# Row pitches of 2080, 1120 and 1056 bytes for the activations of a one-core transformer kernel's projections

## The chip, the cores and the metric

The kernel runs on one core of a Trainium2 chip. The metric is the device time of one execution in microseconds (us), lower is better. Before the change three runs gave 2004.85, 2007.46 and 2011.32 us, so the median is 2007.46 us. SBUF is the on-chip memory of 128 partitions, PSUM the accumulator memory behind TensorE. PE is TensorE, DVE is VectorE, ACT is ScalarE, POOL is GpSimd and SP is SyncE.

## What is computed

Two small networks run one after the other on 256 tokens of width 1024, at batch 1, all in float32. The first has two blocks with 256 context tokens beside the 256 latent ones: neighbourhood attention with spatial gating and then retention, each followed by a convolutional feed-forward layer. The second puts 16 learnt tokens ahead of the 256, and has an mLSTM with an RG-LRU branch and then differential attention, each followed by a squared-ReLU MLP. Cut to the parts that matter here, which are the products of activations with large weights:

```python
h_lat @ w_in                                  # hybrid and retention input projections, 256 or 512 tokens
a = dwconv3(h @ w_in, conv_w, conv_b)         # ffn: D_MODEL 1024 -> 2 * 2816
gate, up = jnp.split(a, 2, axis=-1)
(jax.nn.silu(gate) * up) @ w_out              # ffn: 2816 -> 1024
proj = hn @ w_in                              # mLSTM / RG-LRU, 272 tokens
y @ w_out
a = jax.nn.relu(hn @ w1); (a * a) @ w2        # mlp: 1024 -> 4096 -> 1024, 272 or 256 tokens
```

## The kernel before

Everything stays in SBUF feature-major: a partition holds a feature, a row along the partition holds the tokens of one chunk of 128 features. There are three token counts: T1 = 512 (context and latent), SEQ = 256, and T2 = 272 (16 learnt tokens and 256).

A product in float32 is split in three. Weights stream in by DMA in slots of 2048 columns into two buffers `w_raw`; ScalarE rounds a slot to the high part `w_hi` (line 387), VectorE subtracts to get the low part `w_lo` (line 397). Activations are kept as a high and a low part too: `H_hi`/`H_lo` for the inputs of projections, `R_hi`/`R_lo` for the input of retention, `F_hi`/`F_lo` for the hidden layer of the ffn and the mlp. `project()` then issues, for every chunk k of the contraction and every output tile c, three matmuls into one PSUM tile: high by high, high by low, low by high. In most projections the weights are the stationary operand (128 by 128) and the activation row is the moving one (lines 462, 463, 464). In those of kind "tok" (`hyb_v0`, `hyb_v1`, `ret_v`) it is the other way: 128 tokens of an activation row are loaded as the stationary operand, and 256 weights move (lines 457, 458, 459). The loads (LDWEIGHTS) of one matmul run beside the stream of the matmul before it.

All projections are in the list `PROJ`, K chunks by C tiles by n slots each. They hold 11280 of the 13373 matmuls. The engines' programs are written out in the order of the network, with waits on semaphores between them; attention, retention and mLSTM steps are slipped between the matmuls of a projection as "fills".

Where the rows stand in SBUF is written by hand. `at(name, shape, offset)` places a tensor at `base + offset` with `base = 4224`, which is 128 modulo 256. The weight parts start at `base` plus 16 KB and 32 KB, and a tile of them is 512 bytes wide, so that each stationary tile of weights starts at 128 modulo 256. The activations are placed thus:

- `Hhi512`/`Hlo512`, and `Fhi512`/`Flo512`: 2048 bytes a row, all rows at 128 modulo 256.
- `Rhi`/`Rlo`: 2048 bytes a row, all rows at 192 modulo 256.
- `Hhi256`/`Hlo256` and `Fhi256`/`Flo256` (the ffn of the second block): 1024 bytes a row, all rows at 192.
- `Hhi272`/`Hlo272`, `Fhi272`/`Flo272`, `ABhi`/`ABlo`: ROW = 288 elements, 1152 bytes a row; rows of even k at 192, of odd k at 64. The last mlp and the output projection of the differential attention use these rows too, with 256 tokens of them.

```python
H_hi = {T1: at("Hhi512", [P, DC, T1], h0, F32R), SEQ: at("Hhi256", [P, DC, SEQ], h0 + 64, F32R),
        T2: at("Hhi272", [P, 16, ROW], h0 + 64, F32R)}
R_hi, R_lo = at("Rhi", [P, DC, T1], h0 + 64, F32R), at("Rlo", [P, DC, T1], h0 + HB + 256 + 64, F32R)
```

```python
pe.matmul(o, w_hi[:, r, w], x_hi(k), start=k == 0, stop=False)
pe.matmul(o, w_hi[:, r, w], x_lo(k), start=False, stop=False)
mm = pe.matmul(o, w_lo[:, r, w], x_hi(k), start=False, stop=k == last)
```

Of the kernel before, what the change touches and what calls it, by code (L numbers as in the profile page):

```python
# [19 lines left out]
F32R = mybir.dt.float32r  # L20
# [4 lines left out]
P = 128  # L25
D = 1024
DC = D // P
SEQ = 256
CTX = 256
META = 16  # L30
T1 = CTX + SEQ
T2 = META + SEQ
# [4 lines left out]
FFH = 11  # L37
MLH = 16
# [133 lines left out]
def stack_kernel(nc, t, out, layers):  # L172
# [3 lines left out]
    with ctx:  # L176
# [3 lines left out]
        def at(name, shape, offset, dt=F32):  # L180
            assert offset + 4 * int(np.prod(shape[1:])) <= 229344 - base, name
            return nc.alloc_sbuf_tensor_at(name, shape, dt, offset=base + offset)

        KB = 1024
# [2 lines left out]
        w_lo = at("w_lo", [P, 2, SLOT], 32 * KB, F32R)  # L187
        X = at("X", [P, DC, T1], 48 * KB)
        HB = 16 * 288 * 4
        ROW = 288  # L190
        h0 = 64 * KB
        c0 = h0 + 2 * HB + 128
        at_const = [c0]
# [1 line left out]
        def const(name, shape):  # L195
# [18 lines left out]
        warm = const("warm", [P, 8])  # L214
        A = (at_const[0] + 255) // 256 * 256

        H_hi = {T1: at("Hhi512", [P, DC, T1], h0, F32R), SEQ: at("Hhi256", [P, DC, SEQ], h0 + 64, F32R),
                T2: at("Hhi272", [P, 16, ROW], h0 + 64, F32R)}
        H_lo = {T1: at("Hlo512", [P, DC, T1], h0 + HB + 256 + 0, F32R), SEQ: at("Hlo256", [P, DC, SEQ], h0 + HB + 256 + 64, F32R),
                T2: at("Hlo272", [P, 16, ROW], h0 + HB + 64, F32R)}  # L220

        R_hi, R_lo = at("Rhi", [P, DC, T1], h0 + 64, F32R), at("Rlo", [P, DC, T1], h0 + HB + 256 + 64, F32R)

        Y = at("Y", [P, DC, T1], A)
        nt0 = A + 60 * KB - 256
# [7 lines left out]
        ada_first = [at(f"ada_first{i}", [P, SLOT], o) for i, o in enumerate(  # L233
            (nt0 + 18 * KB, A + 50 * KB, A, A + 8 * KB, A + 16 * KB, A + 24 * KB, A + 34 * KB, A + 42 * KB))]
        ada_ring = at("ada_ring", [P, 3, SLOT], nt0 + 18 * KB)
        ada_rows = [at("ada_rows0", [P, 2, 256], A + 32 * KB), at("ada_rows1", [P, 1, 256], h0 + 16 * KB + 128)]
        sq2 = at("sq2", [P, 2, T2], A + 85 * KB)
        sq2_acc = at("sq2_acc", [P, T2], A + 88 * KB)
        root2 = at("root2", [P, T2], A + 90 * KB)
# [2 lines left out]
        root4 = at("root4", [P, T2], A + 58 * KB)  # L242
        last = at("last", [P, DC, SEQ], h0)

        F_hi = {T1: at("Fhi512", [P, FFH, T1], A + 16 * KB, F32R), SEQ: at("Fhi256", [P, FFH, SEQ], A + 16 * KB + 64, F32R),
                T2: at("Fhi272", [P, MLH, 288], A + 16 * KB + 64, F32R)}
        F_lo = {T1: at("Flo512", [P, FFH, T1], A + 38 * KB, F32R), SEQ: at("Flo256", [P, FFH, SEQ], A + 38 * KB + 64, F32R),
                T2: at("Flo272", [P, MLH, 288], A + 38 * KB + 64, F32R)}
        cgu = at("cgu", [P, 2, 2, T1], A + 60 * KB)
        sg = at("sg", [P, 2, T1], A + 68 * KB)  # L250
        hid = at("hid", [P, 2, T1], A + 72 * KB)
# [30 lines left out]

        qk = at("qk", [P, 16, ROW], A + 64)
        AB_hi, AB_lo = at("ABhi", [P, 8, ROW], A + 64, F32R), at("ABlo", [P, 8, ROW], A + 64 + 32 * ROW, F32R)
        vF = at("vF", [P, 8, T2], A + 64 + 64 * ROW + 0 * 32 * T2)
        og = at("og", [P, 8, T2], A + 64 + 64 * ROW + 1 * 32 * T2)
        xb = at("xb", [P, 8, T2], A + 64 + 64 * ROW + 2 * 32 * T2)
# [2958 lines left out]
```

## Time and profile before

| | |
|---|---|
| median of 3 runs | 2007.46 us |
| lowest and highest run | 2004.85 and 2011.32 us |
| span of the profiled execution, first to last instruction | 2007.2 us |
| PE busy | 1910.4 us, 95% |
| weight loads busy | 1700.7 us, 85% |
| DVE busy | 1240.9 us, 62% |
| ACT busy | 920.2 us, 46% |
| POOL busy | 228.9 us, 11% |
| read from HBM | 293.94 MB, 147 GB/s |

The profiled execution has no time of its own in the page beside its span; the span is 0.3 us below the median of the runs. The profile is of one execution. PE's busy time is that of matmuls whose ends are modelled and which overlap: a matmul's mean duration is longer than the distance from its start to the start of the next. How fast PE goes is read from the starts. The trace gives, for each group of instructions, their number and the first and last start.

### The profile page before, as it was taken

The numbers are of one execution on the slowest core, as the hardware profiler recorded it, in microseconds if no ns is written. First come the engines' busy times: TensorE is split into PE (matmuls) and PEld (weight loads), VectorE is DVE, ScalarE is ACT, GpSimd is POOL, SyncE is SP. The second block draws the span as 40 slices with busy tenths as digits, with TensorE's granted clock in tenths as the row PEclk, the third lists the DMA queues.
The fourth block names the chain that finished last, engine by engine and source line by source line (L and its number), as shares of the span: only waits on it lengthen the run. The fifth ranks groups of instructions, "written<-read, shape, count | busy, mean of one in ns | idle before, by whom it ended". The sixth has DMA issues, their size and how long they took to land.

```text
span 2007.2 us, 33468 instructions
## 1 busy us (share of the span) xinstructions
PE 1910.4 (95%) x13373; PEld 1700.7 (85%) x13373; DVE 1240.9 (62%) x1853; ACT 920.2 (46%) x1441; POOL 228.9 (11%) x179
## 2 busy tenths in 40 slices
PE   5999989999999899999989998999999999989998
PEld 3776757778888589998889998998899999879997
DVE  5455365543564646677576767666875557787564
ACT  5344353322332522177464654357554444655353
POOL 2000104430452000032000000000000010000001
PEclk9999989999999999999999999999999999999999
DMA  9611465433223433222445553532345453225553
GB/s 389 235 63 64 168 231 189 162 118 108 105 72 106 168 129 112 97 85 84 168 164 175 190 178 126 187 127 85 132 174 178 169 182 133 95 95 177 187 182 126
DMA packets 43951, 296.79 MB, mean 148 GB/s; under 512 B 4976, under 2 KB 6128, under 8 KB 11696
## 3 DMA queue, kind: packets, MB, share of 16 engines
q1 hardware_dynamic: 36576, 247.48, 35.6%
q10 hardware_dynamic: 6048, 42.50, 5.9%
q0 software_dynamic: 1200, 5.02, 0.7%
q8 instruction: 91, 1.49, 0.3%
q14 instruction: 36, 0.29, 0.0%
HBM read 293.94 MB, written 1.05 MB: 147 GB/s over the span
## 4 chain that ended last, share of the span: by engine, by line
PE 82%; DVE 10%; ACT 4%; DMA 2%; issue 2%; POOL 1%; DVEq 0%; ACTq 0%; SPq 0%; POOLq 0%
PE acc L462 23%; PE acc L463 22%; PE acc L464 22%; DVE w_lo L397 2%; PE acc L457 2%; PE acc L459 2%; PE acc L458 2%; PE wk L555 2%; PE wk L1733 1%; ACT w_hi L387 1%; PE acc L1722 1%; DMA ada_ring<-in_w_ada 1%; PE wk L1462 1%; PE acc L1483 1%; PE wk L1470 1%
## 5 line engine op out<-in xcount | busy, mean ns | idle before, releaser
L397 DVE TENSOR_TENSOR w_lo<-w_raw,w_hi 128x1024 fp32r<-128x1024 f32 (+2 forms) x472 | 575.4, 1258 | 181.1 <-ACT w_hi L387 179.6
L462 PE MATMUL acc<-Hhi,w_hi 128*128 128x272 f32 (+2 forms) x2048 | 654.6, 320 | 22.8 <-DVE Hlo L826 7.6
L387 ACT ACTIVATE w_hi<-w_raw 128x1024 fp32r<-128x1024 f32 (+2 forms) x472 | 452.3, 1005 | 429.9 <-PE acc L464 332.9
L463 PE MATMUL acc<-Hlo,w_hi 128*128 128x272 f32 (+2 forms) x2048 | 637.7, 311 | 0.0
L464 PE MATMUL acc<-Hhi,w_lo 128*128 128x272 f32 (+2 forms) x2048 | 636.2, 311 | 0.0
L462 PEld LDWEIGHTS acc<-Hhi,w_hi 128*128 128x128 f32 x2048 | 388.9, 190 | 69.2 <-issue 39.5
L464 PEld LDWEIGHTS acc<-Hhi,w_lo 128*128 128x128 f32 x2048 | 388.0, 189 | 19.7
L463 PEld LDWEIGHTS acc<-Hlo,w_hi 128*128 128x128 f32 x2048 | 388.8, 190 | 18.1
L462 PE MATMUL acc<-Fhi,w_hi 128*128 128x256 f32 (+2 forms) x864 | 263.5, 305 | 3.3 <-DVE w_lo L397 1.8
L463 PE MATMUL acc<-Flo,w_hi 128*128 128x256 f32 (+2 forms) x864 | 263.4, 305 | 0.0
L464 PE MATMUL acc<-Fhi,w_lo 128*128 128x256 f32 (+2 forms) x864 | 262.8, 304 | 0.0
L462 PEld LDWEIGHTS acc<-Fhi,w_hi 128*128 128x128 f32 x864 | 162.6, 188 | 12.2 <-POOL Flo L1152 2.4
L463 PEld LDWEIGHTS acc<-Flo,w_hi 128*128 128x128 f32 x864 | 162.6, 188 | 6.7
L464 PEld LDWEIGHTS acc<-Fhi,w_lo 128*128 128x128 f32 x864 | 162.3, 188 | 6.9
L1108 ACT ACTIVATE cgu<-acc,vec 128x512 f32<-128x512 f32 x44 | 34.2, 779 | 125.6 <-PE acc L464 125.6
L1130 DVE SCALAR_TENSOR_TENSOR cgu<-acc,vec,cgu 128x510 f32<-128x510 f32 x44 | 32.6, 743 | 88.7 <-ACT cgu L1108 88.7
L462 PE MATMUL acc<-Rhi,w_hi 128*128 128x256 f32 (+1 forms) x256 | 84.3, 329 | 2.0 <-DVE Rlo L826 1.8
L464 PE MATMUL acc<-Rhi,w_lo 128*128 128x256 f32 (+1 forms) x256 | 78.8, 308 | 0.0
L463 PE MATMUL acc<-Rlo,w_hi 128*128 128x256 f32 (+1 forms) x256 | 78.8, 308 | 0.0
L457 PE MATMUL acc<-w_hi,Rhi 128*128 128x256 f32 x256 | 72.1, 282 | 0.0
L459 PE MATMUL acc<-w_hi,Rlo 128*128 128x256 f32 x256 | 70.8, 277 | 0.0
L458 PE MATMUL acc<-w_lo,Rhi 128*128 128x256 f32 x256 | 70.8, 276 | 0.0
(415 smaller groups left out, 2662.3 us busy)
## 6 DMA issues: line engine op xcount, KB each, us to landing
w_raw<-in_w_ffn_in SPq DMA_DIRECT2D x44, 1024.0 KB, 4.8
ada_ring<-in_w_ada ACTq DMA_DIRECT2D x40, 1024.0 KB, 5.9
w_raw<-in_w_mlp_in SPq DMA_DIRECT2D x32, 1024.0 KB, 4.9
w_raw<-in_w_mlp_out SPq DMA_DIRECT2D x32, 1024.0 KB, 4.8
w_raw<-in_w_ffn_out SPq DMA_DIRECT2D x32, 704.0 KB, 4.1
ada_first<-in_w_ada SPq DMA_DIRECT2D x8, 1024.0 KB, 20.2
w_raw<-in_w_ret_v SPq DMA_DIRECT2D x8, 1024.0 KB, 4.8
w_raw<-in_w_ret_g SPq DMA_DIRECT2D x8, 1024.0 KB, 4.7
```

The source lines that it names most:

```text
L387: act.activation(w_hi[:, r, a:b], w_raw[:, r, a:b], ACT.Copy).then_inc(hi_done, 1)
L397: dve.tensor_tensor(w_lo[:, r, a:b], w_raw[:, r, a:b], w_hi[:, r, a:b].bitcast(F32), ALU.subtract).then_inc(lo_done, 1)
L457: pe.matmul(o, x_hi(k)[:, toks], w_hi[:, r, w], start=k == 0, stop=False)
L458: pe.matmul(o, x_hi(k)[:, toks], w_lo[:, r, w], start=False, stop=False)
L459: mm = pe.matmul(o, x_lo(k)[:, toks], w_hi[:, r, w], start=False, stop=k == last)
L462: pe.matmul(o, w_hi[:, r, w], x_hi(k), start=k == 0, stop=False)
L463: pe.matmul(o, w_hi[:, r, w], x_lo(k), start=False, stop=False)
L464: mm = pe.matmul(o, w_lo[:, r, w], x_hi(k), start=False, stop=k == last)
L555: mm = pe.matmul(wk[b:b + 32, bank, 0:256], cvec[:, k, 30 - 2 * j:62 - 2 * j], w[:, k * 256:(k + 1) * 256], start=first and k < 4, stop=la ...
L1108: act.activation(cgu[:, r, c, 0:n], acc_tile(p, r, c), ACT.Identity, bias=Vd("conv_b", m + layer * 44), scale=Vd("conv_w", m + (layer * 3 ...
L1130: dve.scalar_tensor_tensor(seqs(o, 1, SEQ), seqs(acc_tile(p, r, c), 0, SEQ - 1), w, seqs(o, 1, SEQ), ALU.mult, ALU.add).then_inc(conv_left, 1)
L1462: mm = pe.matmul(wk[:, 2 * (i % 2) + hd, 0:keys], q_sb[b:b + 64, hp, tt * P:(tt + 1) * P], k_sb[b:b + 64, hp, 0:keys], start=True, stop=True)
```

## The change

All rows get a pitch that is an odd multiple of 32 bytes. `H_hi`, `H_lo`, `R_hi` and `R_lo` at 512 tokens get 520 elements (2080 bytes, 32 modulo 256), the 256-token rows of H and F get 264 elements (1056 bytes, 32 modulo 256), and ROW becomes 280 elements (1120 bytes, 96 modulo 256). The eight rows of a contraction of eight chunks then start at eight different places modulo 256, the multiples of 32. The first row of every tensor stands where it stood. The 512-token F rows, the rows of the hybrid output projection (`SGhi`, `AThi` and their low parts) and of the retention output (`rv_out`) keep their pitch. `qk`, `ABhi` and `ABlo` follow ROW, and the tensors that are placed behind them move down by multiples of 256 bytes. `ada_rows1` is moved out of the way of the longer rows. Only addresses change: each engine gets the same instructions in the same order, with the same shapes and the same waits.

```diff
-        ROW = 288
+        ROW = 280
...
+        def rows(name, n, width, pitch, offset):
+
+            return at(name, [P, n, pitch], offset, F32R)[:, :, 0:width]
+
+        PITCH1, PITCH2 = 520, 264
+        H_hi = {T1: rows("Hhi512", DC, T1, PITCH1, h0), SEQ: rows("Hhi256", DC, SEQ, PITCH2, h0 + 64),
                 T2: at("Hhi272", [P, 16, ROW], h0 + 64, F32R)}
...
+        H_lo = {T1: rows("Hlo512", DC, T1, PITCH1, h0 + HB + 256), SEQ: rows("Hlo256", DC, SEQ, PITCH2, h0 + HB + 256 + 64),
                 T2: at("Hlo272", [P, 16, ROW], h0 + HB + 64, F32R)}
...
-        R_hi, R_lo = at("Rhi", [P, DC, T1], h0 + 64, F32R), at("Rlo", [P, DC, T1], h0 + HB + 256 + 64, F32R)
+        R_hi, R_lo = rows("Rhi", DC, T1, PITCH1, h0 + 64), rows("Rlo", DC, T1, PITCH1, h0 + HB + 256 + 64)
...
-        ada_rows = [at("ada_rows0", [P, 2, 256], A + 32 * KB), at("ada_rows1", [P, 1, 256], h0 + 16 * KB + 128)]
+        ada_rows = [at("ada_rows0", [P, 2, 256], A + 32 * KB), at("ada_rows1", [P, 1, 256], h0 + 17 * KB)]
...
+        F_hi = {T1: at("Fhi512", [P, FFH, T1], A + 16 * KB, F32R), SEQ: rows("Fhi256", FFH, SEQ, PITCH2, A + 16 * KB + 64),
+                T2: at("Fhi272", [P, MLH, ROW], A + 16 * KB + 64, F32R)}
+        F_lo = {T1: at("Flo512", [P, FFH, T1], A + 38 * KB, F32R), SEQ: rows("Flo256", FFH, SEQ, PITCH2, A + 38 * KB + 64),
+                T2: at("Flo272", [P, MLH, ROW], A + 38 * KB + 64, F32R)}
```

## Rows read from the trace of the kernel before

**Rows 1.** The page: busy time by engine, and PE and its clock in 40 slices.
```profile
PE 1910.4 (95%) x13373; PEld 1700.7 (85%) x13373; DVE 1240.9 (62%) x1853; ACT 920.2 (46%) x1441; POOL 228.9 (11%) x179
...
PE   5999989999999899999989998999999999989998
...
PEclk9999989999999999999999999999999999999999
```

**Rows 2.** The page: the chain that ended last, share of the span by engine.
```profile
PE 82%; DVE 10%; ACT 4%; DMA 2%; issue 2%; POOL 1%; DVEq 0%; ACTq 0%; SPq 0%; POOLq 0%
```

**Rows 3.** Matmul groups by form: count, busy us, mean ns; idle before, releaser.
```profile
L462 PE MATMUL acc<-Hhi,w_hi 128*128 128x272 f32 x912 | 273.9, 300 | 11.5 <-DVE Hlo L856 6.2 <-DVE Hlo L2448 3.5 <-ACT IF L2368 0.6
...
L462 PE MATMUL acc<-Hhi,w_hi 128*128 128x512 f32 x480 | 194.0, 404 | 3.1 <-DVE Hlo L826 3.1
...
L462 PE MATMUL acc<-Hhi,w_hi 128*128 128x256 f32 x656 | 186.6, 284 | 8.2 <-DVE Hlo L826 4.5 <-DVE Hlo L856 1.3 <-DVE w_lo L397 1.2
...
L457 PE MATMUL acc<-w_hi,Rhi 128*128 128x256 f32 x256 | 72.1, 282 | 0.0
```

**Rows 4.** Four long stretches: busy us of each engine, clock, DMA.
```profile
core 0: us, PE busy (x) PEld busy (x) DVE busy (x) ACT busy (x) POOL busy (x), PEclk, DMA share, GB/s
484.00:603.50 119.50, 119.50 (x529) 99.01 (x528) 68.36 (x64) 43.14 (x53) 55.27 (x30) 1.00 0.26 89
...
1107.20:1169.30 62.10, 62.10 (x530) 62.10 (x529) 49.05 (x83) 38.10 (x62) 0.00 (x0) 1.00 0.51 176
1612.80:1660.70 47.90, 47.90 (x385) 47.90 (x384) 28.68 (x33) 22.30 (x32) 8.32 (x5) 1.00 0.52 176
1951.00:1995.70 44.70, 44.70 (x386) 44.70 (x385) 20.70 (x24) 20.16 (x30) 8.25 (x5) 1.00 0.38 139
```

**Rows 5.** One line's matmuls, `ffn0_in1`, 512 tokens: first and last start.
```profile
L462 PE MATMUL acc<-Hhi,w_hi x176: 388/389/390, 484.0 to 603.0; 128*128 128x512 f32 x176
```

**Rows 6.** The same of `ret_k`, three slots, 512 tokens, rows at 192.
```profile
L464 PE MATMUL acc<-Rhi,w_lo x48: 391/392/393, 703.3 to 735.6; 128*128 128x512 f32 x48
```

**Rows 7.** The same of `ffn1_in1`, 256 tokens, rows at 192.
```profile
L462 PE MATMUL acc<-Hhi,w_hi x176: 278/279/280, 1107.2 to 1169.0; 128*128 128x256 f32 x176
```

**Rows 8.** The same of `mlp1_out1`, 256 tokens, rows at 192 and 64.
```profile
L462 PE MATMUL acc<-Fhi,w_hi x128: 278/279/280, 1951.0 to 1995.4; 128*128 128x256 f32 x128
```

**Rows 9.** The same of `mlp0_out1`, 272 tokens, rows at 192 and 64.
```profile
L462 PE MATMUL acc<-Fhi,w_hi x128: 283/287/291, 1612.8 to 1660.5; 128*128 128x272 f32 x128
```

**Rows 10.** The same of `ret_v`, one slot: activations stationary at 192, weights moving at 128.
```profile
L457 PE MATMUL acc<-w_hi,Rhi x31: 275/276/286, 758.4 to 768.6; 128*128 128x256 f32 x31
```

**Rows 11.** Timeline of `hyb_v0`, activations stationary at 128, weights moving at 128: start us.
```profile
75.93 0.28 PE L457 MATMUL acc<-w_hi,Hhi 128*128 128x256 f32 x1
...
77.36 0.28 PE L457 MATMUL acc<-w_hi,Hhi 128*128 128x256 f32 x1
```

**Rows 12.** Timeline of `mlp0_out1`, starts of five chunks, first even.
```profile
1630.06 0.29 PE L462 MATMUL acc<-Fhi,w_hi 128*128 128x272 f32 x1
...
1630.44 0.29 PE L462 MATMUL acc<-Fhi,w_hi 128*128 128x272 f32 x1
...
1630.81 0.29 PE L462 MATMUL acc<-Fhi,w_hi 128*128 128x272 f32 x1
...
1631.19 0.28 PE L462 MATMUL acc<-Fhi,w_hi 128*128 128x272 f32 x1
...
1631.56 0.29 PE L462 MATMUL acc<-Fhi,w_hi 128*128 128x272 f32 x1
```

**Rows 13.** Timeline of `mlp1_out1`, starts of three chunks, first even.
```profile
1969.89 0.28 PE L462 MATMUL acc<-Fhi,w_hi 128*128 128x256 f32 x1
...
1970.25 0.28 PE L462 MATMUL acc<-Fhi,w_hi 128*128 128x256 f32 x1
...
1970.59 0.28 PE L462 MATMUL acc<-Fhi,w_hi 128*128 128x256 f32 x1
```

More of the change, by code:

```diff
@@ L215, in stack_kernel @@
         A = (at_const[0] + 255) // 256 * 256
-        H_hi = {T1: at("Hhi512", [P, DC, T1], h0, F32R), SEQ: at("Hhi256", [P, DC, SEQ], h0 + 64, F32R),
+        def rows(name, n, width, pitch, offset):
+            return at(name, [P, n, pitch], offset, F32R)[:, :, 0:width]
+        PITCH1, PITCH2 = 520, 264
+        H_hi = {T1: rows("Hhi512", DC, T1, PITCH1, h0), SEQ: rows("Hhi256", DC, SEQ, PITCH2, h0 + 64),
                 T2: at("Hhi272", [P, 16, ROW], h0 + 64, F32R)}
-        H_lo = {T1: at("Hlo512", [P, DC, T1], h0 + HB + 256 + 0, F32R), SEQ: at("Hlo256", [P, DC, SEQ], h0 + HB + 256 + 64, F32R),
+        H_lo = {T1: rows("Hlo512", DC, T1, PITCH1, h0 + HB + 256), SEQ: rows("Hlo256", DC, SEQ, PITCH2, h0 + HB + 256 + 64),
                 T2: at("Hlo272", [P, 16, ROW], h0 + HB + 64, F32R)}
-        R_hi, R_lo = at("Rhi", [P, DC, T1], h0 + 64, F32R), at("Rlo", [P, DC, T1], h0 + HB + 256 + 64, F32R)
+        R_hi, R_lo = rows("Rhi", DC, T1, PITCH1, h0 + 64), rows("Rlo", DC, T1, PITCH1, h0 + HB + 256 + 64)
         Y = at("Y", [P, DC, T1], A)
@@ L243, in stack_kernel @@
         last = at("last", [P, DC, SEQ], h0)
[L245 to L248, printed above, removed]
+        F_hi = {T1: at("Fhi512", [P, FFH, T1], A + 16 * KB, F32R), SEQ: rows("Fhi256", FFH, SEQ, PITCH2, A + 16 * KB + 64),
+                T2: at("Fhi272", [P, MLH, ROW], A + 16 * KB + 64, F32R)}
+        F_lo = {T1: at("Flo512", [P, FFH, T1], A + 38 * KB, F32R), SEQ: rows("Flo256", FFH, SEQ, PITCH2, A + 38 * KB + 64),
+                T2: at("Flo272", [P, MLH, ROW], A + 38 * KB + 64, F32R)}
         cgu = at("cgu", [P, 2, 2, T1], A + 60 * KB)
```

## The prediction, made before the changed kernel was run

> **What bounds the kernel now.** I read the page first: PE is busy for 95% of the span, at full clock in nearly every slice [rows 1], and the chain that ended last is PE for 82% of it [rows 2]. The groups by form show that matmuls of projections hardly wait: the 912 of one form waited 11.5 us in all [rows 3]. The table of stretches shows PE busy without a break at a granted clock of 1.00, the level of 2.4 GHz, while DVE, ACT and DMA have room [rows 4]. So in these stretches the time is the number of matmuls times the distance between their starts, and nothing that this change does elsewhere can be late. The question is only whether the distance depends on where the rows stand.
>
> It does, and the trace shows how much. A matmul of T columns needs at least T cycles, 106.7 ns for 256, 113.3 for 272 and 213.3 for 512. What the starts show beyond that I call the surcharge. Lines 462, 463 and 464 take turns, so the distance is (last start - first start) / (count - 1) / 3. I write d for the moving row's place minus the stationary tile's place, modulo 256.
>
> - 512 columns, d = 0: (603.0 - 484.0) / 175 / 3 = 226.7 ns, surcharge 13.3 [rows 5].
> - 512 columns, d = +64: (735.6 - 703.3) / 47 / 3 = 229.1 ns, surcharge 15.7 [rows 6].
> - 256 columns, d = +64: (1169.0 - 1107.2) / 175 / 3 = 117.7 ns, surcharge 11.0 [rows 7].
> - 256 columns, d = +64 and -64 by turns: (1995.4 - 1951.0) / 127 / 3 = 116.5 ns, surcharge 9.9 [rows 8].
> - 272 columns, d = +64 and -64 by turns: (1660.5 - 1612.8) / 127 / 3 = 125.2 ns, surcharge 11.9 [rows 9].
> - 256 columns, d = -64 (weights move, activations are loaded): (768.6 - 758.4) / 30 / 3 = 113.3 ns, surcharge 6.7 [rows 10].
> - 256 columns, d = 0, the same way round: (77.36 - 75.93) / 12 = 119.2 ns, surcharge 12.5 [rows 11].
>
> Between the last two only the place differs, and it is worth 5.8 ns in each matmul. The timelines show the same inside one contraction: a chunk of three matmuls takes 0.38, 0.37, 0.38, 0.37 us as the place changes from 192 to 64 [rows 12], and 0.36, 0.34 us at 256 columns [rows 13]. So the distance depends on how the moving stream and the weight load that runs beside it stand to each other, over and above the columns.
>
> On ports the Trainium skill speaks against any effect: SBUF — State Buffer, in the section Who interferes with whom, gives PE one read port for the moving operand and an independent one for LDWEIGHTS, and says that PE never waits on anyone. By that rule alone no address would matter and the time would stay at 2007.5 us. The difference between chunks of one contraction [rows 12, 13] does not agree with it, so I give it only a small chance below.
>
> **The change part by part.** It adds, removes and moves no instruction; it changes places. Of the 11280 matmuls of projections 10176 get new places: all but those of `hyb_out` (192), the first block's ffn outputs (528) and `ret_out` (384). One nanosecond on each is 10.2 us, half a per cent. With the new pitches the moving rows of weights-stationary projections stand at all eight multiples of 32 modulo 256, hence d at all eight values; in `ret_v` and `hyb_v` the stationary tiles do. The trace knows three values of d: 0 (13.3 at 512 columns, 12.5 at 256), +64 (15.7 and 11.0) and -64 (6.7). It has none at 128, and none at an odd multiple of 32. The price of the average place is thus the unknown. Bounds: from below the cheapest row, 6.7 [rows 10]; from above, 12.5 at 256 columns and 15.7 at 512 [rows 11, 6]. The value I take is 10.0 at 256 columns: the pair of opposite places measured 9.9 [rows 8], and the mean of the three single places is (12.5 + 11.0 + 6.7) / 3 = 10.1 [rows 7, 10, 11]. If the price goes up and down once around the circle of 256 bytes, a pair half a circle apart has the same mean as the whole circle.
>
> - 512 columns at d = 0 (`hyb_g`, `hyb_qk0` to 3, `hyb_u`, `ffn0_in0`, `ffn0_in1`): 480 chunk tiles [rows 3], 1440 matmuls. I take the fall that 256 columns have from d = 0 to the mean, 12.5 - 10.0 = 2.5 ns: -3.6 us. Bounds: 13.3 - 6.7 = 6.6 ns, -9.5 us; and 15.7 - 13.3 = 2.4 ns, +3.5 us.
> - 256 columns at d = +64 (`ret_q`, `ret_g`, the second ffn in and out): 192 + 384 + 1056 + 528 = 2160 matmuls, 11.0 - 10.0 = 1.0 ns: -2.2 us. Bounds: -9.3 us (6.7) and +3.2 us (12.5).
> - `ret_k`, 192 matmuls, 15.7 to 10.8 (13.3 less the same 2.5): -0.9 us; bounds -1.7 and 0.
> - `hyb_v0` and 1, 192 matmuls, 12.5 to 10.0: -0.5 us; bounds -1.1 and 0.
> - `ret_v`, 256 chunk tiles [rows 3], 768 matmuls. It stands at the cheapest place of all and loses it: 6.7 to 10.0, +2.5 us; bounds 0 and 768 x 5.8 = +4.5 us.
> - 272 columns: 3696 matmuls (912, 256 and 64 tiles of H, F and AB), and 256 columns on the same rows: the last mlp with 1536 and the attention output with 192. They have two opposite places now and get eight around the same circle. By the argument above: 0. Bounds: 3696 x (11.9 - 6.7) = -19.2 and 1728 x (9.9 - 6.7) = -5.5 us; upwards, to the dearer of the present chunks. Two chunks take 6 x 125.2 = 751 ns and differ by about 6 ns (rows 12 in steps of 10), so the dearer one is 1 ns above the mean for each matmul: +3.7 us; at 256 columns 12.5 - 9.9 = 2.6 ns: +4.5 us.
>
> Sum: -3.6 - 2.2 - 0.9 - 0.5 + 2.5 + 0 = -4.7 us. The span of 2007.2 us becomes 2002.5, and with the 0.3 us by which the median of the runs lies above it 2002.8 us, 0.23% less. A change of less than 0.3%, 6 us, can't be told from none here. All bounds from below together give -46.3 us, all from above +19.4 us.
>
> Other engines: they write the same rows, at starts that stay multiples of 32 bytes. I cost that at nothing: DVE is busy for 49 and ACT for 38 of 62 us in the fullest of the 256-column stretches [rows 4], and the writers of a split weight slot don't touch the moved rows at all. If a DVE write of an activation row became slower, only the first tile of a projection would see it, where the waits on `Hlo` come to 9.7 us in all of the 272-column form [rows 3].
>
> **The rivals.**
>
> Rival A, slower: rows that start at an odd multiple of 32 are dear. Half of all chunks stand there afterwards, none does now: all places of the trace are multiples of 64. The surcharges look like whole steps of 6.7 ns, the time in which a stream passes 64 bytes: 6.7 at d = -64, twice that (13.3) at d = 0. If the moving operand is read in pieces of 64 bytes, a row that starts in the middle of one needs one piece more. Half a step is 3.3 ns on 5088 matmuls, +17.0 us; a whole one is 6.7 ns, +33.9 us. With the sum above this gives 2020 and 2037 us; I take 2020. It decides from 4.7 us / 5088 = 0.9 ns on. For it speaks the size of the steps, against it that nothing in the trace shows reading in such pieces.
>
> Rival B, much faster: what costs time is that the two streams keep the same relation from chunk to chunk. With places that walk on by 32 or 96 bytes the meetings are short, and the unknown values of d are as cheap as -64. With a mean surcharge of 8.4, halfway between 6.7 and 10.0, the terms are 1440 x 4.9 = 7.1, 2160 x 2.6 = 5.6, 192 x 7.3 = 1.4, 192 x 4.1 = 0.8, 3696 x 3.5 = 12.9, 1728 x 1.5 = 2.6, less 768 x 1.7 = 1.3: -29.1 us, 1978 us. For it: the spread of prices shows that 6 ns can be had. Against it: the rows that alternate already are not cheap, 11.9 at 272 columns [rows 9].
>
> Rival C: places don't matter, or the runs of the projections are all at their mean already: 2007.5 us. Rows 12 and 13 speak against it.
>
> **How the numbers follow.** The forecast has 0.43, its own range is 1995 to 2010 us; of this 0.15 lies below 2001.4, 0.26 within 6 us of before and 0.02 above 2013.5. Rival A has 0.28 (0.25 slower, 0.03 within), B 0.24, all faster, C 0.05. So faster by over 0.3% 0.39, within 0.3% 0.34, slower 0.27. The range of 1985 to 2023 us leaves out half of B and the dear third of A, 0.2 together.
>
> **What would show it.** Right: `ffn0_in1` takes about 118.1 instead of 119.5 us for its 528 matmuls, `ffn1_in1` 61.5 instead of 62.1, the mlp stretches stay at 47.9 and 44.7, and `ret_v` gets slower, 113.3 to some 116.7 ns. The distances inside a contraction differ from chunk to chunk with period eight. Rival A: every second chunk is dearer by 10 ns or more in its three matmuls, and the 272-column stretch grows past 49 us. Rival B: the same stretch falls below 46.8 us. Rival C: all distances as before. The forecast is wrong above all if the price at the five unseen places is far from that of the three seen.

## The result and the profile after

| | before | changed |
|---|---|---|
| median | 2007.39 us (4 runs) | 2022.94 us (4 runs) |
| lowest and highest | 2004.85 and 2011.32 us | 2021.99 and 2024.34 us |
| span of the profiled execution | 2007.2 us | 2020.3 us |

The changed kernel is slower: the ratio is 1.0074, with a 95% interval of 1.0061 to 1.0087, or +15.5 us by the medians. The prediction had said 2002.8 us, a fall. The changed kernel's profiled execution took 2022.08 us at a span of 2020.3, so a time lies about 1.8 us above its span. The profiled execution of before was thus one of the slower ones of its kernel, which is why the spans differ by 13.1 us only.

The page of the changed kernel: busy time by engine, PE and its granted clock in 40 slices, and the chain that ended last by engine, as in [rows 1] and [rows 2].

```profile
PE 1928.8 (95%) x13373; PEld 1713.0 (85%) x13373; DVE 1240.3 (61%) x1853; ACT 920.7 (46%) x1441; POOL 229.9 (11%) x179
...
PE   5999989999999899999899998999999999989998
...
PEclk9999989999999899999999999999999999989999
...
PE 84%; DVE 9%; ACT 4%; issue 2%; DMA 1%; POOL 1%; ACTq 0%; DVEq 0%; POOLq 0%
```

The same number of matmuls keeps PE busy for 18.4 us more, DVE and ACT need what they needed, and PE's share of the chain went from 82 to 84%. So the time went into the matmuls. Where, the four long stretches of [rows 4] show. Here are the same projections in the changed kernel, with the window's start and end, then busy time and count for each engine, clock, DMA share and GB/s.

```profile
core 0: us, PE busy (x) PEld busy (x) DVE busy (x) ACT busy (x) POOL busy (x), PEclk, DMA share, GB/s
485.90:608.40 122.50, 122.50 (x528) 98.95 (x527) 68.33 (x64) 43.17 (x53) 55.32 (x30) 1.00 0.25 88
1115.60:1178.00 62.40, 62.40 (x530) 62.40 (x529) 49.07 (x83) 38.12 (x62) 0.00 (x0) 1.00 0.50 175
1622.90:1670.80 47.90, 47.90 (x384) 47.90 (x383) 28.68 (x33) 22.29 (x32) 8.34 (x5) 1.00 0.52 175
1963.50:2008.80 45.30, 45.30 (x385) 45.30 (x384) 20.68 (x24) 20.16 (x30) 8.23 (x5) 1.00 0.39 137
```

`ffn0_in1` with its 528 matmuls went from about 119.5 to 122.5 us, `ffn1_in1` from 62.1 to 62.4, `mlp0_out1` stayed at 47.9, and `mlp1_out1` went from 44.7 to 45.3. PE was never idle in them and the granted clock was 1.00, as before. The line of after that answers to each of [rows 5] to [rows 10], in that order: the matmuls of one source line with their number, durations in ns (least, median, greatest), first and last start in us, and the form.

```profile
L467 PE MATMUL acc<-Hhi,w_hi x176: 388/395/399, 485.9 to 608.0; 128*128 128x512 f32 x176
...
L469 PE MATMUL acc<-Rhi,w_lo x48: 392/395/400, 708.3 to 741.0; 128*128 128x512 f32 x48
...
L467 PE MATMUL acc<-Hhi,w_hi x176: 278/281/286, 1115.6 to 1177.7; 128*128 128x256 f32 x176
...
L467 PE MATMUL acc<-Fhi,w_hi x128: 275/281/287, 1963.5 to 2008.6; 128*128 128x256 f32 x128
...
L467 PE MATMUL acc<-Fhi,w_hi x128: 285/287/291, 1622.9 to 1670.7; 128*128 128x272 f32 x128
...
L462 PE MATMUL acc<-w_hi,Rhi x31: 277/281/285, 764.0 to 774.6; 128*128 128x256 f32 x31
```

Distances from start to start, worked out as in the prediction (starts are given to 0.1 us, which is 0.2 to 0.3 ns in a distance over 128 or 176 starts and about 1 ns over 31 or 48):

| rows | before | after | what it adds |
|---|---|---|---|
| 512 columns, H, `ffn0_in1` | 226.7 | 122.1 / 525 = 232.6 ns | 1056 matmuls in the two halves of the ffn, +6.2 us |
| 512 columns, R, `ret_k` | 229.1 | 32.7 / 141 = 231.9 | 192, +0.5 us |
| 256 columns, H, `ffn1_in1` | 117.7 | 62.1 / 525 = 118.3 | 1584 in the second ffn, +1.0 us |
| 256 columns, F at ROW, `mlp1_out1` | 116.5 | 45.1 / 381 = 118.4 | 1536 in the last mlp, +2.9 us (by the stretches four times 0.6, +2.4 us) |
| 272 columns, `mlp0_out1` | 125.2 | 47.8 / 381 = 125.5 | 3696, at most +1.1 us, by the window of the same 47.9 us about nothing |
| 256 weights moving, `ret_v`, first slot | 113.3 | 10.6 / 90 = 117.8 | see below |

`ret_v` as a whole is read from the first and the last start of one of its lines, before and then after (256 matmuls each, all slots with what lies between them):

```profile
L457 PE MATMUL acc<-w_hi,Rhi x256: 275/276/470, 758.4 to 851.3; 128*128 128x256 f32 x128
```

```profile
L462 PE MATMUL acc<-w_hi,Rhi x256: 276/281/470, 764.0 to 860.5; 128*128 128x256 f32 x128
```

It is 92.9 us before and 96.5 after, +3.6 us. The whole list comes to some 14 us, against 13.1 us between the two spans. The +6.2 us of the ffn take the first half, `ffn0_in0`, to lose as much as the second. The stretches of the hybrid projections and of `ffn0_in0`, in this order and in the columns of the table of stretches above, before and then after:

```profile
30.60:203.70 173.10, 167.77 (x1027) 123.16 (x1026) 89.10 (x144) 74.25 (x162) 17.85 (x14) 0.99 0.41 149
287.30:422.10 134.80, 134.68 (x692) 104.24 (x693) 75.79 (x76) 54.93 (x75) 55.46 (x30) 0.99 0.48 165
```

```profile
30.40:202.60 172.20, 166.93 (x1027) 121.78 (x1026) 87.93 (x144) 74.31 (x162) 18.66 (x14) 1.00 0.41 151
285.90:424.10 138.20, 138.11 (x694) 105.36 (x694) 76.27 (x76) 55.01 (x75) 55.58 (x30) 0.98 0.47 161
```

`ffn0_in0` lost about 3 us, as assumed (134.8 to 138.2 us, at a granted clock of 0.99 and 0.98). The hybrid stretch, in which PE has gaps, did not get longer in this pair of traces, so nothing is put down to its 512-column matmuls. The one thing that did not fit was `ret_out`. No address of it changed, yet it ran faster, by this line over its last seven slots, before and then after:

```profile
L462 PE MATMUL acc<-rv_out,w_hi x112: 278/279/355, 952.9 to 992.2; 128*128 128x256 f32 x112
```

```profile
L467 PE MATMUL acc<-rv_out,w_hi x110: 276/276/276, 963.0 to 1000.1; 128*128 128x256 f32 x110
```

39.3 / 333 = 118.0 ns became 37.1 / 327 = 113.5 ns. That is as large a step as the effect under study, so the first experiment had to repeat both kernels.

### The profile page after: what moved, and what is told of

Same layout as the page of the kernel before. It is cut to its first block, busy times and chain, and to the rows that moved or that the text cites. A ratio compares the mean times of both kernels' runs of the same rounds, so it can differ in the third digit from the quotient of the medians.

```text
span 2020.3 us, 33468 instructions
## 1 busy us (share of the span) xinstructions
PE 1928.8 (95%) x13373; PEld 1713.0 (85%) x13373; DVE 1240.3 (61%) x1853; ACT 920.7 (46%) x1441; POOL 229.9 (11%) x179
## 4 chain that ended last, share of the span: by engine, by line
PE 84%; DVE 9%; ACT 4%; issue 2%; DMA 1%; POOL 1%; ACTq 0%; DVEq 0%; POOLq 0%
PE acc L467 23%; PE acc L469 22%; PE acc L468 22%; DVE w_lo L402 2%; PE acc L462 2%; PE acc L464 2%; PE acc L463 2%; PE wk L560 2%; PE wk L1738 1%; ACT w_hi L392 1%; PE acc L1727 1%; PE wk L1467 1%; DVE X L1078 1%; DVE nt L1084 1%; PE acc L1488 1%
```

## The experiments

### Both kernels once more

Nothing is edited. Here and below, a kernel for which one time is given ran once, and what is concluded from it rests on the distances in its trace.

> The kernel before, once more, to see whether the distance between matmul starts in each projection is a fixed property of its addresses. In the changed kernel the distance in ret_out fell from 117.8 to 113.3 ns although no address of that projection changed. Theory A (the distance follows from the two places alone): every projection repeats, ret_out 117.8, ffn0_in1 226.7, ffn1_in1 117.8, mlp0_out1 125.2, mlp1_out1 116.7, ret_v 113.5 ns. Theory B (a place allows several stable rhythms and something else picks one): some of these differ from the first trace by a step of about 4 to 7 ns, ret_out first of all, at 113.3.

> The changed kernel, once more. Theory A: ret_out 113.3 again, all others as in its first trace: ffn0_in1 232.5, ffn1_in1 118.3, mlp0_out1 125.3, mlp1_out1 118.3, ret_v 118.4 ns. Theory B: ret_out may be at 117.8 now, while the projections on rows that walk through eight places, which average over relations, stay within 0.3 ns of their first values.

Measured: 2004.28 us for before (span 2002.5) and 2022.07 us for the changed kernel (span 2020.3). In the repeated kernel before, `ret_q` had another distance than in the first trace. First trace, then repeat:

```profile
L462 PE MATMUL acc<-Rhi,w_hi x64: 278/279/283, 735.8 to 758.0; 128*128 128x256 f32 x64
```

```profile
L462 PE MATMUL acc<-Rhi,w_hi x64: 275/276/277, 734.6 to 756.0; 128*128 128x256 f32 x64
```

117.5 ns and 21.4 / 189 = 113.2 ns, same kernel, same addresses. In the repeated changed kernel `ret_out` was back at (1001.8 - 962.9) / 330 = 117.9 ns:

```profile
L467 PE MATMUL acc<-rv_out,w_hi x111: 278/280/280, 962.9 to 1001.8; 128*128 128x256 f32 x111
```

The first slot of `ret_v`, which had 113.3 ns in the first trace of the kernel before [rows 10], had 10.2 / 87 = 117 ns in the repeat:

```profile
L457 PE MATMUL acc<-w_hi,Rhi x30: 280/281/283, 756.4 to 766.6; 128*128 128x256 f32 x30
```

So at 256 columns one place has more than one stable rhythm. In these traces a projection kept its rhythm as long as nothing interrupted PE, the last seven slots of `ret_out` through more than 300 matmuls, and changed it only across an interruption. `ffn0_in1` at d = 0 and the 272-column rows had one distance in both traces of the kernel before (226.7, 125.2). Theory B holds for 256 columns only, and theory A for the rest. The loss of the change is no accident of rhythm: the projections on walking rows repeated to within 0.2 ns where nothing interrupts them. `ffn0_in1` in the repeated changed kernel, again 122.1 / 525 = 232.6 ns:

```profile
L467 PE MATMUL acc<-Hhi,w_hi x176: 387/395/399, 486.2 to 608.3; 128*128 128x512 f32 x176
```

### Rows that walk in steps of 64 bytes

The edit is one of the changed kernel.

```diff
-        ROW = 280
+        ROW = 272
...
-        PITCH1, PITCH2 = 520, 264
+        PITCH1, PITCH2 = 528, 272
```

> The changed kernel with pitches of 2112, 1088 and 1088 bytes: rows walk in steps of 64 bytes through four places, all multiples of 64, none at an odd multiple of 32. Theory A1 (rows at odd multiples of 32 are dear): the loss goes: ffn0_in1 at most 227 ns, mlp1_out1 at most 116.7, span at or below that of the kernel before. Theory A2 (the walk itself is dear, that is that the relation of two neighbouring chunks differs, whatever the step): ffn0_in1 stays near 232 ns, ret_v near 118, span near 2018 us. Theory A3 (each place has its price and the old ones were cheap): in between, with the three distances inside a chunk repeating with period four.

Measured: 2026.48 us, no faster than the changed kernel. `ffn0_in1`:

```profile
L467 PE MATMUL acc<-Hhi,w_hi x176: 388/395/399, 489.2 to 610.8; 128*128 128x512 f32 x176
```

121.6 / 525 = 231.6 ns, 1 ns less than with steps of 32, and 5 more than before. No row stands at an odd multiple of 32 here, and nearly all of the loss is still there. So odd multiples of 32 as such, the mechanism of rival A, are not the cause at 512 columns. The time is 4 us above the changed kernel's; part of it is that the 272-column rows, now 64 bytes apart, take 48.1 / 381 = 126.2 ns in `mlp0_out1` instead of 125.5:

```profile
L467 PE MATMUL acc<-Fhi,w_hi x128: 287/288/289, 1627.8 to 1675.9; 128*128 128x272 f32 x128
```

### Old pitches, odd places

```diff
-        H_hi = {T1: at("Hhi512", [P, DC, T1], h0, F32R), SEQ: at("Hhi256", [P, DC, SEQ], h0 + 64, F32R),
-                T2: at("Hhi272", [P, 16, ROW], h0 + 64, F32R)}
+        H_hi = {T1: at("Hhi512", [P, DC, T1], h0 + 32, F32R), SEQ: at("Hhi256", [P, DC, SEQ], h0 + 96, F32R),
+                T2: at("Hhi272", [P, 16, ROW], h0 + 96, F32R)}
...
-        R_hi, R_lo = at("Rhi", [P, DC, T1], h0 + 64, F32R), at("Rlo", [P, DC, T1], h0 + HB + 256 + 64, F32R)
+        R_hi, R_lo = at("Rhi", [P, DC, T1], h0 + 96, F32R), at("Rlo", [P, DC, T1], h0 + HB + 256 + 96, F32R)
```

The edit is one of the kernel before. The low parts move with the high ones, and `Fhi256` and `rv_out` with theirs to an offset of 32. `Fhi272` stays.

> The kernel before with its old pitches, 2048, 1024 and 1152 bytes, where rows do not walk, but moved to odd multiples of 32: H at 512 tokens to d = +32, R and H at 256 tokens to d = +96, F at 256 tokens and the rows of ret_out to d = +32, H at 272 tokens to d = +96 and -32 by turns; F at 272 tokens is left where it was. Theory A1 (odd multiples of 32 are dear): ffn0_in1 at 232 ns or more, ffn1_in1 and ffn1_out1 at 119 or more, the 272-token H projections 2 ns or more above the F ones at 125.2. Theory A2 (the walk is dear, a fixed place is not): ffn0_in1 stays near 227, the 256-column ones near 113 to 118. Theory A3: each at a price of its own, on either side.

Measured: 2022.70 us. `ffn0_in1` at d = +32, `ret_k` at +96, `ffn1_in1` at +96:

```profile
L462 PE MATMUL acc<-Hhi,w_hi x176: 393/395/399, 485.0 to 607.5; 128*128 128x512 f32 x176
...
L464 PE MATMUL acc<-Rhi,w_lo x48: 393/394/395, 707.8 to 740.7; 128*128 128x512 f32 x48
...
L462 PE MATMUL acc<-Hhi,w_hi x176: 278/280/283, 1117.4 to 1180.4; 128*128 128x256 f32 x176
```

233.3, 233.3 and 120.0 ns. Rows that don't walk are as slow as rows that do, so the walk isn't the cause either (theory A2). The 272-column rows hardly changed: `mlp0_in1` at +96 and -32 took 47.9 / 381 = 125.7 ns, where theory A1 had expected 2 ns more than the 125.2 of the rows that stayed.

```profile
L462 PE MATMUL acc<-Hhi,w_hi x128: 285/288/291, 1576.9 to 1624.8; 128*128 128x272 f32 x128
```

At this point odd places alone could still be dear and a walk of 64 dear for its own reason; the two runs with the remaining places decided that.

### The remaining places

The same edit with other offsets: 128 and 192 for the 512-token H and R, 128 for the 256-token H, 0 for `rv_out`; then 160, 224, 160 and 32. `Fhi256` stands at 192 and then 224, the 272-token H at 0 and then 32. `ada_rows1` stands at `h0 + 17 * KB` as in the change.

> The kernel before with its old pitches and fixed places, for the two places that no run has shown: H at 512 tokens at d = +128, R at d = -64, H at 256 tokens at d = +128, F at 256 tokens at d = -64, the rows of ret_out at d = 0, H at 272 tokens at d = 0 and +128 by turns. Theory A3, sharpened (at 512 columns only d = 0 is cheap, 226.7, and everything else costs 229 to 233): ffn0_in1 231 to 233 and ret_k likewise. Rival (cheap and dear change smoothly around the circle): ret_k at d = -64 is far below 228.9, near 220, as the 256-column rows at d = -64 suggested in the prediction, and d = +128 is near it. For 256 columns theory B expects values out of 113.3, 116.7, 117.8 and 120.0 at every place.

> The same for d = -96 and -32: H at 512 tokens at d = -96, R at d = -32, H at 256 tokens at -96, F at 256 tokens at -32, the rows of ret_out at -96, H at 272 tokens at +32 and -96 by turns. With this run the price of 512 columns is known at all eight places, 226.7 at 0, 233.3 at +32, 228.9 at +64, 233.4 at +96 so far. If the walk itself costs nothing, the mean of the eight is the 232.5 ns of the changed kernel, so the four missing places average 234.4; if a walk costs something of its own, they average clearly less. Theory A1 in its weaker form (odd multiples of 32 dearer than even ones): both odd places here near 233, both even ones of the other run near 229.

Measured: 2020.14 and 2020.05 us. In the first, `ffn0_in1` at d = +128, `ret_k` at -64, and `ret_out` at 0:

```profile
L462 PE MATMUL acc<-Hhi,w_hi x176: 392/394/398, 484.9 to 607.4; 128*128 128x512 f32 x176
...
L464 PE MATMUL acc<-Rhi,w_lo x48: 393/396/398, 707.7 to 740.6; 128*128 128x512 f32 x48
...
L462 PE MATMUL acc<-rv_out,w_hi x108: 283/283/283, 961.0 to 999.5; 128*128 128x256 f32 x108
```

233.3, 233.3 and 38.5 / 321 = 119.9 ns. In the second, `ffn0_in1` at d = -96 and `ret_k` at -32:

```profile
L462 PE MATMUL acc<-Hhi,w_hi x176: 392/397/400, 486.9 to 609.9; 128*128 128x512 f32 x176
...
L464 PE MATMUL acc<-Rhi,w_lo x48: 395/396/396, 710.2 to 743.1; 128*128 128x512 f32 x48
```

234.3 and 233.3 ns. With this the price of a 512-column matmul whose rows all stand at one place is known all around the circle:

| d | 0 | +32 | +64 | +96 | +128 | -96 | -64 | -32 |
|---|---|---|---|---|---|---|---|---|
| ns | 226.7 | 233.3 | 229.1 | 233.3 | 233.3 | 234.3 | 233.3 | 233.3 |

It isn't smooth. One place is cheap, one is half cheap, and six cost 6.6 to 7.6 ns more than the cheap one. The smooth rival in the expectation (`ret_k` near 220 at -64) was off by 13 ns. The mean of the eight is 232.1 ns, and the walk of the changed kernel has 232.6. So the changed kernel pays about the mean of all places, where the kernel before paid the cheapest. It is not exactly a mean: the walk in steps of 64 bytes visits d = 0, +64, +128 and -64, whose prices have a mean of 230.6, and it took 231.6. Nor do the places keep their prices in a walk. By the starts in the trace of the changed kernel, the chunks of `ffn0_in1` at d = 0 take 231.3 ns a matmul in every output tile but the first, not 226.7, and those at -64 and -32 about 231.5 instead of 233.3. Taken together the two walks cost 0.5 and 1 ns more than the mean of their places; why, no run took apart.

### Is it the relation to the weights?

Two kernels: the one before with every SBUF tensor 64 bytes higher, and the one before with the weight buffers alone 64 bytes lower.

```diff
-        base = 4224
+        base = 4224 + 64
```

```diff
-        w_raw = at("w_raw", [P, 2, SLOT], 0)
-        w_hi = at("w_hi", [P, 2, SLOT], 16 * KB, F32R)
-        w_lo = at("w_lo", [P, 2, SLOT], 32 * KB, F32R)
+        w_raw = at("w_raw", [P, 2, SLOT], -64)
+        w_hi = at("w_hi", [P, 2, SLOT], 16 * KB - 64, F32R)
+        w_lo = at("w_lo", [P, 2, SLOT], 32 * KB - 64, F32R)
```

> The kernel before with every tensor in SBUF moved up by 64 bytes, weights and activations alike, so that all relations d stay and all absolute places change. Theory D (only the relation of the moving row to the weights loaded beside it counts): ffn0_in1 226.7, ret_k 228.9, mlp0_out1 125.2 ns and the 256-token ones in one of their known rhythms, 113.3, 116.7 or 117.8. Theory P (the absolute place of the row counts): the prices change as for rows moved alone; ffn0_in1 gets at least 2 ns dearer, as ret_k is at 192 modulo 256.

> The kernel before with only the weight buffers moved, down by 64 bytes; every activation row stays. So d grows by 64 everywhere, in the projections whose rows were never touched too. If only the relation to the weights counts, ffn0_in1 and both 512-token ffn outputs go from 226.7 to the 228.9 ns of d = +64, ret_k from 228.9 to the 233.3 of +128, ffn1_in1 from 117.8 to 118.7 or 120.0, mlp0_out1 from 125.2 to the 126.1 of the pair 0 and +128. If the weights have no part in it (the rows collide with something else, such as the writes of VectorE or the DMA), nothing changes.

Measured: 2011.39 us with all moved together, within the spread of before (2002.93 to 2012.47 us in 19 runs), and `ffn0_in1` unchanged at 119.0 / 525 = 226.7 ns:

```profile
L462 PE MATMUL acc<-Hhi,w_hi x176: 389/389/389, 486.4 to 605.4; 128*128 128x512 f32 x176
```

With the weights alone moved 2021.73 us. `ffn0_in1`, `ret_k`, and `ffn0_out1` (without its first slot), whose activation rows have never moved in any of the kernels:

```profile
L462 PE MATMUL acc<-Hhi,w_hi x176: 392/392/392, 484.9 to 605.1; 128*128 128x512 f32 x176
...
L464 PE MATMUL acc<-Rhi,w_lo x48: 390/393/404, 706.2 to 739.0; 128*128 128x512 f32 x48
...
L462 PE MATMUL acc<-Fhi,w_hi x77: 394/394/472, 614.0 to 666.2; 128*128 128x512 f32 x77
```

229.0, 232.6 and 52.2 / 228 = 228.9 ns. The first and the last are the price of +64 to 0.1 ns. `ret_k`, now at +128, is 0.7 ns below the 233.3 of the table by the rounded starts, and 1 ns below by the unrounded starts of its last two slots (232.3), so this is the price of +128 only roughly. `mlp0_out1` went to 48.1 / 381 = 126.2 ns. What counts is the relation between the row that moves and the weight tile that is loaded beside it; the absolute place of `ffn0_in1`'s rows made no difference.

### Is it the pitch itself?

```diff
-        H_hi = {T1: at("Hhi512", [P, DC, T1], h0, F32R), SEQ: at("Hhi256", [P, DC, SEQ], h0 + 64, F32R),
+        H_hi = {T1: at("Hhi512", [P, DC, 576], h0, F32R)[:, :, 0:T1], SEQ: at("Hhi256", [P, DC, SEQ], h0 + 64, F32R),
```

`H_lo` gets the same pitch at a place that is also d = 0, and `ada_rows1` moves out of the way.

> The kernel before with a pitch of 2304 bytes for the 512-token rows of H: longer rows as in the change, even longer, but 2304 is a multiple of 256, so every row stays at d = 0. If the place modulo 256 is all that counts, ffn0_in1 stays at 226.7 ns. If a pitch that is no power of two costs something by itself, or a larger modulus is at work, it rises, to 232 if that were the whole cause.

Measured: 2009.66 us, `ffn0_in1` at 226.7 ns:

```profile
L462 PE MATMUL acc<-Hhi,w_hi x176: 389/389/389, 484.7 to 603.7; 128*128 128x512 f32 x176
```

This longer pitch costs nothing. Its rows stand at distances that are multiples of 256 bytes but not of 512, which is what the counting modulo 256 rests on.

### The two parts of the change alone

The changed kernel with ROW = 288 and PITCH2 = 256 (the 512-token rows alone), and the changed kernel with PITCH1 = 512 (the other rows alone).

> The changed kernel with ROW back at 288 and the 256-token rows back at 1024 bytes; only the 512-token rows of H and R keep 2080. If each part acts by its own matmuls alone: ffn0_in1 232.5 and ret_k 232.5 as in the changed kernel, ret_v in the walk at 118.4, and everything behind as before (mlp0_out1 125.2, mlp1_out1 116.7). In time: 1440 x 5.8 ns + 192 x 3.5 ns + 768 x 0.7 to 5 ns = +9.5 to +13 us against before. Rival (the loss is spread over all parts, or is a matter of rhythm and not of rows): less than +6 us.

> The changed kernel with the 512-token rows back at 2048 bytes; only ROW = 280 and the 1056-byte rows stay. By the traces so far: ffn1 1584 x 0.6 ns, the last mlp 1536 x 1.7 ns, the 272-token rows 3700 x 0.1 ns: +3.9 us against before, 0.2%, and with the +10.9 us of the 512-token rows alone this gives the 15 us of the whole change. Rival (the parts are not additive): the difference to 15.5 us is in here, +5 us or more, or nothing at all.

Measured: the 512-token rows alone 2017.80 us (4 runs), ratio to before 1.0063 (1.0046 to 1.0079), +10.9 us against 2006.92. The others alone 2009.73 us (10 runs), ratio 1.0019 (1.0010 to 1.0029), +2.6 us against 2007.17. Together +13.5 us of the 15.5, and within the interval of the whole. For the others alone +3.9 us had been expected. `mlp1_out1`, first in the kernel with the 512-token rows alone, then in the other:

```profile
L467 PE MATMUL acc<-Fhi,w_hi x128: 278/278/279, 1957.5 to 2001.9; 128*128 128x256 f32 x128
```

```profile
L467 PE MATMUL acc<-Fhi,w_hi x128: 275/281/287, 1951.0 to 1996.1; 128*128 128x256 f32 x128
```

116.5 and 118.4 ns, each part acting on its own matmuls. Four fifths of the loss come from the 512-token rows of H and R: 6.2 us in the ffn, 0.5 in `ret_k`, 3.6 in `ret_v`, together 10.3 of the 10.9 us measured.

### A try at a better version

The kernel before, with the 256-token rows of the second ffn at 1152 bytes; written as an edit of the changed kernel it is:

```diff
-        ROW = 280
+        ROW = 288
...
-        PITCH1, PITCH2 = 520, 264
+        PITCH1, PITCH2 = 512, 288
```

> A try at a version better than both: the kernel before, with the 256-token rows of the second ffn at the pitch of the last mlp, 1152 bytes, so that rows stand at d = +64 and -64 by turns. The last mlp runs at 116.7 ns on such rows in every trace, the ffn at 117.8 on rows that all stand at +64. If the pair carries over: ffn1_in1 and the ffn outputs at 116.7, 1584 x 1.1 ns = -1.7 us, 0.09%, which the trace can show and the times hardly. Rival (the ffn has its own rhythm): 117.8 again.

Measured: 2005.62 us (10 runs), ratio to before 0.9997 (0.9982 to 1.0011), no difference. `ffn1_in1`:

```profile
L467 PE MATMUL acc<-Hhi,w_hi x176: 277/280/282, 1104.2 to 1166.1; 128*128 128x256 f32 x176
```

61.9 / 525 = 117.9 ns, not 116.7. The last mlp stands at the same pair of places and runs at 116.7 in this very trace, so this is again a matter of rhythm. The expectation's "in every trace" does not hold either: in the kernel with odd places, where the F rows of the last mlp had not moved, `mlp1_out1` took 44.9 / 381 = 117.8 ns.

```profile
L462 PE MATMUL acc<-Fhi,w_hi x128: 277/280/283, 1964.3 to 2009.2; 128*128 128x256 f32 x128
```

What picks a rhythm at 256 columns stays open; no run took it apart. None of the kernels beats the one before.

## Why the prediction was wrong

**What bounds the kernel** was right. The stretches have PE without a gap in both kernels, no other engine became late, and the loss lies in the distance from start to start. That places modulo 256 count was right as well: moving the weights by 64 bytes took `ffn0_in1` from 226.7 to 229.0 ns and `ret_k` from 229.1 to 232.6. The Trainium skill (SBUF — State Buffer, Who interferes with whom) gives PE independent read ports for the moving operand and for LDWEIGHTS and has it never wait on anyone; read as a rule that no address matters, it does not agree with these distances, and the measurement decides.

**The 512-column term failed.** The prediction put it: "I take the fall that 256 columns have from d = 0 to the mean, 12.5 - 10.0 = 2.5 ns: -3.6 us". Measured is a rise of 5.9 ns, from 226.7 to 232.6, seen as +6.2 us in the ffn. At 512 columns d = 0 is the cheapest place of all eight, not a dear one. I took the shape of the curve from 256 columns with the weights moving and laid it on 512 columns with the activations moving, although the trace had a 512-column row at another place, `ret_k` at d = +64 with 15.7 [rows 6], and it was dearer than d = 0, not cheaper. I used it as a bound only (+3.5 us). Even that bound was too small: the mean of the places lies above it, and the term at 232.6 ns would be 1440 x 5.9 = +8.5 us if the hybrid projections lost as much as the ffn. `ret_k` went the wrong way with it: -0.9 us predicted, +0.5 measured.

**The cheapest row was not a place.** The 6.7 ns of `ret_v` were read as the price of d = -64 [rows 10]. It is one of the rhythms of 256 columns: the same first slot of `ret_v` ran at 117 ns in the repeated kernel before, while `ret_q` at +64 ran at 113.2 there, and `ret_out` at +64 at 113.5 in the changed one. With that the circle of three prices from which 10.0 came had no ground. The mean surcharge at 256 columns in the changed kernel is 118.3 - 106.7 = 11.6.

**The 256-column terms**, with 10.0 as their base, were off by about the same: -1.0 ns each was predicted for `ffn1_in1`, `ret_q` and `ret_g`, +0.6 measured for `ffn1_in1`. The last mlp was to stay and rose by 1.9 ns, +2.9 us by the starts and +2.4 by the stretches. Whether its places or its rhythm gave the 116.5 ns is open: with the same places for these rows it also ran at 117.8.

**The 272-column term** of 0 held: 47.9 us before and after. That is luck as far as the argument goes: the price does not go once up and down around the circle at 512 columns, and at 256 the pair gave the wrong number.

**`ret_v`** was right in sign and a little small: +2.5 us predicted, +3.6 measured. Its reason, a price of the place -64 itself, is not shown. But by the starts in both traces of the kernel before, the other seven slots of `ret_v` ran at 113.4 ns, so the loss of this projection is no matter of which trace was taken.

**Rival A** named 2020 us and the time came out 2022.9, but for another reason. Rows at odd multiples of 32 are not dear as such: at 512 columns +128 and -64 cost as much as +32, +96 and -32. The upper end of the range, 2023 us, owed its place to that rival, and that the time lies just inside it is luck. **Rival B** and **rival C** are out: no walk came near a surcharge of 6.7 or of 8.4 ns, and places matter.

**The sum against the medians.** The 0.3 us between span and median in the prediction was an accident of which execution had been profiled. It has no part in the miss.

## What to carry to other kernels

When matmuls follow each other without a gap, read their distance from the starts, and list it by the place of the moving row relative to the stationary tile modulo 256 bytes. In this kernel 512-column rows belong at the same place as the weights, and a pitch for them should be a multiple of 256 bytes: spreading rows over the places made them pay the average or up to 1 ns more, which can only be a gain if the present place is dearer than that. Before an estimate carries a price from one width to another, or from weights moving to activations moving, see whether any row of the right width speaks against it, and repeat the trace of the unchanged kernel once: a distance that changes between two traces of the same kernel is not given by the place alone.

## What the runs showed that was not expected

- The price of a place at 512 columns is one cheap value (226.7 ns at d = 0), one in between (229 at +64) and 233.3 to 234.3 at the six others. Moving the weights instead of the rows gave the same 229 for +64, and 232.6 for +128.
- In a walk the places do not keep these prices: the chunks at d = 0 take 231.3 ns in the walk of the changed kernel, and a walk through 0, +64, +128 and -64 takes 231.6 ns where the four alone have a mean of 230.6.
- At 256 columns, PE has several rhythms on the same addresses, about 113.3 and 117.8 ns for d = +64, and held one through more than 300 matmuls. Between two executions of one kernel a projection of 192 matmuls differed by 0.8 us for this alone.
- Moving all tensors by 64 bytes left `ffn0_in1` at 226.7 ns, while 64 bytes between weights and activations took `ffn0_in1` from 226.7 to 229.0 ns and the kernel, in a single run, to 2021.73 us.
